# The FFN's down products as two 64-row products each

## The edit

In a down unit, each product of 128 rows becomes two products of 64 rows (HD is 64), one with the upper and one with the lower half of the contraction. They are issued one after the other, lie on different halves of the array by their partitions, and add up in different PSUM banks: the unit now uses all four banks of its set. VectorE evacuates the first pair of banks as before, drains, and adds the second pair in another instruction of 640 columns. The order of halves, tiles and passes stays.

```diff
@@ -607,9 +607,23 @@
                         feature_major(base + 2 * BANK, value, h2).then_inc(sig.unit_done, 1)
 
                     def down(n, i=0, between=None, need=None):
+
                         base = claim(n, i)
                         w = split_ap(l, n, GF_T * P).rearrange("p s (f c) -> p s f c", f=GF_T)
-                        feature_major(base, w, a2, between=between, need=need).then_inc(sig.unit_done, 1)
+                        for a in range(2):
+                            for k in range(GF_T):
+                                if need and a == 0:
+                                    need(k)
+                                for v, x in ((0, 0), (0, 1), (1, 0)):
+                                    for r in range(2):
+                                        rows = slice(r * HD, (r + 1) * HD)
+                                        c = base + (2 * r + a) * BANK
+                                        last = mm(ps[:, c:c + HALF], w[rows, v, k, :],
+                                                  a2[rows, x, k, a * HALF:(a + 1) * HALF],
+                                                  start=k == 0 and (v, x) == (0, 0), stop=k == GF_T - 1 and v == 1)
+                            if a == 0 and between:
+                                between()
+                        last.then_inc(sig.unit_done, 1)
 
                     def ffn(s, j):
                         for grp in range(2):
@@ -1406,10 +1420,11 @@
                             dve.wait_ge(sig.unit_done, i2 * 2 + UD(n))
                             dst = dst.rearrange("p (a n) -> p a n", a=2)
                             if grp == 0:
-                                last = V.tensor_copy(dst, acc(half(n)))
+                                V.tensor_copy(dst, acc(half(n)))
                             else:
-                                last = V.tensor_tensor(dst, dst, acc(half(n)), ALU.add)
-                            last.then_inc(sig.unit_evac, 1)
+                                V.tensor_tensor(dst, dst, acc(half(n)), ALU.add)
+                            dve.drain()
+                            V.tensor_tensor(dst, dst, acc(half(n) + 2 * BANK), ALU.add).then_inc(sig.unit_evac, 1)
 
                         y0 = ARENA_W - KT * NTOK
                         for grp in range(2):
```

## What the kernel has to compute

```python
def swiglu(h, w1, w3, w2):
    return (jax.nn.silu(h @ w1) * (h @ w3)) @ w2

def half_ffn(x, j, s):
    h = modulate(rmsnorm(x, g[2 * s]), mod[:, 3 * s], mod[:, 3 * s + 1])
    y = swiglu(h, p['ffn_w1'][l, j], p['ffn_w3'][l, j], p['ffn_w2'][l, j])
    return x + 0.5 * mod[:, 3 * s + 2][:, None] * rmsnorm(y, g[2 * s + 1])
```

## Where the time went without the edit

| | |
|---|---|
| time, median of 3 runs | 3234.19 us |
| the profiled execution: its span | 3229.1 us |
| TensorE busy | 2962.0 us (92%), 21012 products |
| TensorE weight loads busy | 2805.4 us (87%), 21012 |
| VectorE busy | 955.7 us (30%) |
| ScalarE busy | 572.8 us (18%) |
| GpSimd busy | 1360.4 us (42%) |
| chain that ended last | TensorE 85%, VectorE 7%, ScalarE 3% |
| down products (L527, L528, L529 on the tile hidden) | 1408 on each line, 309 to 310 ns each |

### Its profile

The page is one execution under the profiler, slowest core; times in us unless marked ns, Lnnn a source line. Parts: engine busy times, 40 slices in busy tenths (PEclk is TensorE's granted clock), DMA queues, the critical chain, the costliest instruction groups (busy, mean ns, idle before and its releaser), DMA issues.

```text
span 3229.1 us, 50926 instructions
## 1 busy us (share of the span) xinstructions
PE 2962.0 (92%) x21012; PEld 2805.4 (87%) x21012; DVE 955.7 (30%) x1578; ACT 572.8 (18%) x970; POOL 1360.4 (42%) x1556
## 2 busy tenths in 40 slices
PE   6999999799888899999979999997988887999996
PEld 3999999698888799999969999997988886999996
DVE  3110111625455531111141101116246465210112
ACT  2000001312213420000130000013132135100011
POOL 1445445343322345544524454453333223555553
PEclk8999999899899899999989999998998998999998
DMA  6332332211012111233213323322111021112211
GB/s 264 130 126 89 131 130 85 92 68 45 32 40 92 53 53 66 78 128 130 98 66 130 118 97 130 126 81 88 55 45 45 27 105 40 65 62 88 78 58 59
DMA packets 46369, 281.85 MB, mean 87 GB/s; under 512 B 5088, under 2 KB 10720, under 8 KB 20512
## 3 DMA queue, kind: packets, MB, share of 16 engines
q1 hardware_dynamic: 39024, 259.43, 22.2%
q10 hardware_dynamic: 7216, 20.60, 1.7%
HBM read 270.04 MB, written 9.97 MB: 87 GB/s over the span
## 4 chain that ended last, share of the span: by engine, by line
PE 85%; DVE 7%; ACT 3%; issue 2%; DMA 1%; DVEq 0%; POOL 0%; ACTq 0%; SPq 0%
PE ps L527 26%; PE ps L529 25%; PE ps L528 25%; ACT rstd L970 2%; PE ps L753 1%; DVE rstd L1399 1%; PE ps L716 1%; PE ps L696 1%; PE ps L559 1%; ACT arena L970 1%; PE ps L736 1%; DVE arena L1387 1%; DMA first_raw<-in_w_mod 1%; DVE arena L1363 1%; PE ps L548 1%
## 5 line engine op out<-in xcount | busy, mean ns | idle before, releaser
L477 POOL TENSOR_SCALAR wsplit<-raw 128x512 fp32r<-128x512 f32 (+2 forms) x776 | 445.4, 601 | 1828.8 <-issue 788.7
L527 PE MATMUL ps<-h,wsplit 128*128 128x320 f32 (+1 forms) x3488 | 1105.9, 317 | 76.2 <-DVE rstd L1399 32.4
L528 PE MATMUL ps<-h,wsplit 128*128 128x320 f32 (+1 forms) x3488 | 1086.5, 312 | 0.0
L529 PE MATMUL ps<-h,wsplit 128*128 128x320 f32 (+1 forms) x3488 | 1086.3, 311 | 0.0
L482 POOL TENSOR_TENSOR wsplit<-raw,wsplit 128x512 fp32r<-128x512 f32 (+2 forms) x776 | 921.4, 1218 | 0.0
L527 PEld LDWEIGHTS ps<-h,wsplit 128*128 128x128 f32 (+1 forms) x3488 | 662.6, 190 | 115.8 <-DVE rstd L1399 57.5
L528 PEld LDWEIGHTS ps<-h,wsplit 128*128 128x128 f32 (+1 forms) x3488 | 662.9, 190 | 0.0
L529 PEld LDWEIGHTS ps<-h,wsplit 128*128 128x128 f32 (+1 forms) x3488 | 662.0, 190 | 0.0
L527 PE MATMUL ps<-hidden,wsplit 128*128 128x320 f32 x1408 | 435.8, 310 | 3.6 <-issue 3.6
L529 PE MATMUL ps<-hidden,wsplit 128*128 128x320 f32 x1408 | 435.1, 309 | 0.0
L528 PE MATMUL ps<-hidden,wsplit 128*128 128x320 f32 x1408 | 435.0, 309 | 0.0
(11 more groups left out here) (172 smaller groups left out, 2415.8 us busy)
## 6 DMA issues: line engine op xcount, KB each, us to landing
raw<-in_w SPq DMA_DIRECT2D x88, 1024.0 KB, 6.3
raw<-in_w_mod SPq DMA_DIRECT2D x60, 1024.0 KB, 4.9
raw<-in_w SPq DMA_DIRECT2D x64, 704.0 KB, 4.0
raw<-in_w_in SPq DMA_DIRECT2D x30, 1024.0 KB, 4.8
first_raw<-in_w_mod SPq DMA_DIRECT2D x12, 1024.0 KB, 4.9
raw<-in_w_out SPq DMA_DIRECT2D x8, 768.0 KB, 4.3
spill<-xT ACTq DMA_DIRECT2D x2, 2560.0 KB, 7.6
xT<-spill ACTq DMA_DIRECT2D x2, 2560.0 KB, 9.4
```

The lines of the kernel that those rows point to most:

```text
L477: nc.gpsimd.tensor_scalar(w[:, 0, at], src[:, at], 1.0, 1.0, ALU.mult, ALU.mult)\
L527: mm(out, w[0], x[0], start=first, stop=False)
L528: mm(out, w[0], x[1], start=False, stop=False)
L529: return mm(out, w[1], x[0], start=False, stop=last)
```

## Expected

The prediction took TensorE's stream to bound the kernel where the change acts. 55 us more on TensorE and about 4 us for VectorE's second addition made +59 us, so 3293 us, range 3230 to 3400.

## Timing with the edit

Change in run time: +0.3%.

The kernel with the change takes 3242.28 us (median of 6 runs, 3238.34 to 3245.66) against 3230.31 us before in the same comparison (median of 6, 3227.49 to 3235.01): ratio 1.003, 95% interval 1.0018 to 1.0041: 12.0 us slower, with an interval of 6 to 13 us. The profiled execution's span is 3240.0 us against 3229.1.

The account below looks back on a forecast made before the run.

Parts of the forecast that it names:

- the large term: Down units, TensorE: a pair costs 160 ns against 147 for one product, 13 x 4224 = 55 us more.
- TensorE's stream bounds the down units: Down units: TensorE finishes one every 9.68 us, while VectorE sits idle 8.12 us of that.
- the two halves stream at once: Down units: both 64-row products of a pair stream together, as in the neighbourhood attention, 133 ns of columns per pair.
- a pair leaves 27 ns over and not 13: Down units: each pair takes about 27 ns beyond its 133 ns of columns, where one product takes 13 ns.
- VectorE's share: Ends of the four FFNs: the sum of squares waits for VectorE's second addition, about 4 us; elsewhere it hides.
- a gain was possible: Whole kernel: the change could make it faster, to about 3180 us; chance of faster 0.12.
- The strongest way to a faster time: Down units: the two streams each hide the other's 13 ns gap, 133 ns a pair, about 3180 us; faster 0.12.

## Afterwards

### Why the prediction was wrong

Some words first. A down unit makes 128 output features of an FFN's last matrix product: 66 products of 320 columns, 66 pairs since the change, after which VectorE evacuates (reads out) its PSUM banks. Eight down units in a row close each of the two groups of an FFN; with four FFNs there are eight such stages. An up unit makes a hidden tile. A modulation unit is a short run of products between the two, and in five of the eight stages a modulation turn of four 128-row products interrupts a down unit.

The prediction was 59 us more, 55 of them on TensorE and 4 on VectorE. Measured were 12 us (interval 6 to 13). The time, 3242.28 us, lies inside the stated range of 3230 to 3400 us, but only because the range was wide: the large term did not come. The main cause of the 12 us is VectorE's second addition at seven places where TensorE waits for it, 7.4 us by TensorE's waits. With that addition alone the kernel took 3239.58 us against 3231.7 (7.9 us more), with the 64-row products alone 3234.47 (2.8 us more, with an interval that includes no change).

- **That TensorE's stream bounds the down units: right.** VectorE's extra 0.9 us in every unit hides in 57 of the 64; VectorE sits idle for 7.1 us of a unit's 9.68.
- **That the two halves stream at once: right.** With both products on the same half of the array a unit took 19.36 us at full clock instead of 9.68. The Trainium skill says in "TensorEngine Tiling (Array Packing)", Key Properties, that different tiles can load weights and multiply in parallel; the trace agrees, with the two weight loads of a pair, like its two products, 3 to 4 ns apart in the last stage.
- **That a pair leaves 27 ns over and not 13, "because instructions still go out one by one": this is the step that failed.** It priced the change at 13 ns x 4224 = 55 us; the 64-row products alone cost 2.8 us. A pair takes 9.68 us / 66 = 146.7 ns, as one product did: the 13 ns beyond the columns are paid once for both, since the two products of a pair start together (3 to 4 ns apart in the last stage, medians of 1 to 7 ns in the eight). The Trainium skill, "TensorE: Matmul & The Clock Gate", Measured speedup vs the span model, has about 4 ns for each further tile, and the trace agrees.
- **How the 27 ns were read.** Six 64-row products of 512 columns in the attention took 0.80 us to the next group, and half of the 0.16 us beyond 3 x 213 ns was shared out over three pairs, with the rest put down to the start. But the start takes more than half. The same six in the trace before:

```profile
1006.56 0.50 PE L881 MATMUL ps<-na_qk 64*128 64x512 f32 x2
...
1006.89 0.62 PE L881 MATMUL ps<-na_qk 64*128 64x512 f32 x4
```

  The second pair starts 0.33 us after the first (1006.56 to 1006.89). From there to the next group (1007.355) it is 0.46 us for two pairs, 231 ns each: about 18 ns beyond their columns. The first pair has 0.12 of the 0.16 us. What is left still says 18 ns, not 13, for 512 columns; the down units, whose stream of 528 pairs runs on for 77 us, say 13 ns for 320. The six also start in pairs, 3 ns apart, so the trace before already showed that the second product of a pair adds next to nothing.
- **That TensorE loses something beside: a little.** In each of the five stages with a modulation turn the change costs 0.32 us around that turn, and in the three stages that follow directly on an up unit 0.1 us at the first pair: 1.9 us together. The last seven units of a stage take 67.61 us before and after. The Trainium skill, "TensorEngine Tiling (Array Packing)", Key Properties, says that a change of tiling mode drains TensorE; these are the places where 64-row and 128-row products meet, and they agree with it, but no run separates the drain from the rest.
- **The clock at the ends of the FFNs: not counted, and open.** The sum of squares at the ends of the four FFNs took 5.2 us together in the profiled execution before, two of the four at full clock, and 6.9 us after, all four at half clock. With the products alone and with the addition alone it was 6.1 and 6.2 us. These are single executions, so the 1.7 us can't be put down to the change.
- **VectorE's share, 4 us for the ends of four FFNs: right there, and incomplete.** That wait grew by 30.7 - 26.4 = 4.3 us. Left out were the three hand-overs from an FFN's first group to its second, where a modulation unit of 1.05 us is all that lies between the last down unit and an up unit that takes over its banks: 3.1 us. In the last FFN no modulation unit follows but an up unit on the other set of banks, and there the addition costs nothing.
- **That a gain was possible.** The strongest way to a faster time was that each stream hides the other's 13 ns, for 133 ns a pair. The two don't alternate but run side by side (starts 3 to 4 ns apart, then 143 to 144 ns to the next pair), so both have their gap at the same moment. At 320 columns the columns are what counts: with 192 of them a pair fell to 112 ns and the kernel to 3105.28 us, while splitting 128 rows in two leaves as many columns to stream as before.

### What to carry to other kernels

In this kernel, splitting a full 128-row contraction in two halves of the array neither cost nor saved streaming time (146.7 ns for 320 columns either way). It cost the second evacuation, and that only where somebody waits for it. Look for these places at every hand-over: the end of a stage, and wherever a short unit stands between the last use of a set of banks and the next claim of it. And take the price of a product from a long stream, not from a burst of a few, whose first one carries the start.

### What was not expected of the hardware

With both 64-row products on the same half of the array TensorE's records stay busy almost without a gap, 264.80 us of 265.00, and yet the granted clock fell to 0.50 in 5 of the 8 stages of down units; two products then took 533 ns instead of 293. With the same number of products on alternating halves, the clock stayed at 1.00 in the down units of all eight.

The five stages differ from the other three in what the engine did beside. The five begin right behind a modulation unit and are interrupted by a modulation turn; the three that kept the clock, at 19.36 us a unit, follow on an up unit and have no other products in them. In four of the five the clock fell 1.5 to 2.2 us after the start of the turn's last product (in the first stage at 262.16 us, after 259.98), in the fifth 2.4 us into the stage, before its turn. That these products bring the fall about was not tried.

And two 64-row products with weights of their own did not go below about 110 ns a pair at 192 columns, where the columns alone need 80 ns; single 128-row products with 2 to 65 columns mostly stay 111 to 112 ns apart as well.
